# The first chunk of a two-layer decoder step: 64 small bias transfers issued in sixteen sets of four in place of one run

**Trace summary.** One profiled execution on the slowest core, in us unless ns is written; L12 is line 12 of the kernel. 1 busy time (PEld: TensorE's weight loads), 2 busy tenths in 40 slices (PEclk: granted clock), 3 DMA queues, 4 the chain that ended last, 5 costly groups with the idle time before them and its releaser, 6 DMA issues.

```text
span 2067.1 us, 27452 instructions
## 1 busy us (share of the span) xinstructions
PE 1928.1 (93%) x10556; PEld 1723.8 (83%) x10556; DVE 1140.8 (55%) x1991; ACT 901.8 (44%) x1794; POOL 634.9 (31%) x503
## 2 busy tenths in 40 slices
PE   6889998876989999999999999999999999999997
PEld 4667886555779998799899978989997898999797
DVE  8874417724476423845844293584429358442934
ACT  5764435524365312534743153474315347431532
POOL 6466672435612120322121222212121221212121
PEclk9999999988999998999999999999999999999999
DMA  7556983227757574257576725757672575767245
GB/s 258 192 212 261 304 303 135 94 92 279 266 209 271 210 296 166 102 195 275 195 287 256 250 98 193 294 189 292 244 260 103 191 295 186 296 243 264 103 181 186
DMA packets 110481, 451.01 MB, mean 218 GB/s; under 512 B 14836, under 2 KB 55060, under 8 KB 66324
## 3 DMA queue, kind: packets, MB, share of 16 engines
q1 hardware_dynamic: 110352, 449.25, 60.2%
HBM read 362.69 MB, written 86.52 MB: 217 GB/s over the span
## 4 chain that ended last, share of the span: by engine, by line
PE 65%; DVE 21%; issue 5%; ACT 4%; POOL 3%; DMA 2%; SPq 0%; POOLq 0%; DVEq 0%; ACTq 0%
PE psum L1270 56%; DVE conv_out L968 3%; PE psum L1358 2%; DVE scores L1065 2%; PE psum L1326 2%; DVE gate_tanh L1018 2%; DMA w_split<-w_cache 2%; DVE lru_or_o L999 1%; PE psum L1302 1%; POOL w_split L582 1%; PE psum L1341 1%; DVE conv_out L964 1%; DVE scores L1054 1%; DVE inv_rms L943 1%; DVE row_max_neg L1040 1%
## 5 line engine op out<-in xcount | busy, mean ns | idle before, releaser
L1270 PE MATMUL psum<-b_hi,w_split 128*128 128x384 f32 (+2 forms) x2880 | 812.6, 355 | 6.6 <-POOL b_lo L612 3.6
L1270 PE MATMUL psum<-a_hi,w_split 128*128 128x384 f32 (+2 forms) x2560 | 729.5, 359 | 37.6 <-POOL w_split L582 30.0
L1270 PEld LDWEIGHTS psum<-b_hi,w_split 128*128 128x128 f32 x2880 | 534.4, 189 | 59.9 <-issue 24.6
L1270 PEld LDWEIGHTS psum<-a_hi,w_split 128*128 128x128 f32 x2560 | 475.9, 190 | 74.2 <-POOL w_split L582 35.4
L1270 PE MATMUL psum<-b_lo,w_split 128*128 128x384 f32 (+2 forms) x1440 | 505.2, 351 | 0.0
L1270 PE MATMUL psum<-a_lo,w_split 128*128 128x384 f32 (+2 forms) x1280 | 450.1, 352 | 0.0
L591 POOL TENSOR_TENSOR square_sum<-square_sum,square 128x384 f32<-128x384 f32 (+2 forms) x140 | 155.8, 1113 | 426.8 <-ACT square L720 426.8
L1270 PEld LDWEIGHTS psum<-b_lo,w_split 128*128 128x128 f32 x1440 | 273.4, 190 | 11.8 <-issue 0.4
L1270 PEld LDWEIGHTS psum<-a_lo,w_split 128*128 128x128 f32 x1280 | 243.5, 190 | 19.4 <-issue 5.6
L601 POOL TENSOR_TENSOR gate_tanh<-gate_tanh,lru_or_o 128x384 f32<-128x384 f32 (+1 forms) x80 | 88.6, 1112 | 528.1 <-DVE gate_tanh L1018 300.1
L582 POOL TENSOR_TENSOR w_split<-w_stage,w_split 128x1024 fp32r<-128x1024 f32 x68 | 167.6, 2465 | 155.5 <-ACT w_split L713 155.4
(11 more groups left out here) (167 smaller groups left out, 2447.6 us busy)
## 6 DMA issues: line engine op xcount, KB each, us to landing
w_split<-w_cache SPq DMA_DIRECT2D x272, 1024.0 KB, 4.9
w_cache<-w_split SPq DMA_DIRECT2D x68, 1024.0 KB, 7.2
w_stage<-w_big SPq DMA_DIRECT2D x68, 512.0 KB, 5.6
w_split<-w_cache_small SPq DMA_DIRECT2D x64, 256.0 KB, 4.4
x_stage<-x SPq DMA_DIRECT2D x32, 192.0 KB, 5.5
resid<-x SPq DMA_DIRECT2D x4, 1536.0 KB, 9.8
y_out<-resid SPq DMA_DIRECT2D x3, 1536.0 KB, 10.4
w_cache_small<-w_split SPq DMA_DIRECT2D x16, 256.0 KB, 6.2
```

The costliest lines, as they stand in the source:

```text
L1270: ins = nc.tensor.matmul(bank(g, c), W[:, s, w, k, :], x[:, k, 0:tt], start=(k == 0 and n == 0), stop=(k == nk - 1 and n == 2))
```

**Old kernel.**

| | us |
|---|---|
| three timed runs: median (lowest to highest) | 2068.14 (2065.60 to 2069.61) |
| the profiled execution | 2069.04 |
| its span in the trace | 2067.1 |
| PE busy | 1928.1 (93%) |
| DVE busy | 1140.8 (55%) |
| ACT busy | 901.8 (44%) |
| POOL busy | 634.9 (31%) |

**Computes.**

```
h = x
for layer i in (0, 1):
    u = rmsnorm(h)
    y = mixer_i(u @ w_in)                       # times silu(gate), then @ w_out
    h = h + y
    h = h + sigmoid(rmsnorm(h) @ w_gate) * (p[i] @ w_proj)
out = rmsnorm(h)

# attention of the samples: keys are 128 cached ones and the 4 new ones
s = q @ k_all.T / sqrt(64) - slope * dist       # NEG_INF where a key is out of the window
p = softmax(concat([s, sink]))                  # the sink column is dropped again
o = p @ v_all
```

**Modification.** The item at block 62 is taken out. In its place a function `load_bias(i, quad)` issues the four transfers of one i and one key head, and it is called after block c's load and store in chunk 0 at c = 3, 7, 11, ..., 63, sixteen times: block 3 brings (0, 0), block 7 (0, 1), block 63 (3, 3). The first call holds the wait for `masked`. Sources, destinations and the semaphore are as before, and so is DVE's wait for all 64.

```diff
+            def load_bias(i, quad):
+
+                rows, sinks = A["bias_s"], A["vec"]
+                to, at = slice(32 * i + 8 * quad, 32 * i + 8 * quad + 8), slice(32 * quad, 32 * quad + 8)
+                if i == 0 and quad == 0:
+                    sp.wait_ge(masked.sem, masked.at(0, 1))
+                sp.dma_start(TBS[to], rows[at, :, 0:WIN]).then_inc(bias_in.sem, 16)
+                sp.dma_start(SNK[to], sinks[at, V_SINKS:V_SINKS + 2 * SG]
+                             .rearrange("p (a s) -> p a s", a=2)[:, :, 0:2]).then_inc(bias_in.sem, 16)
+                for grp in range(2):
+                    n = ST * (4 * grp + i)
+                    sp.dma_start(TBN[to, :, grp, n:n + ST], rows[at, :, WIN:SW]).then_inc(bias_in.sem, 16)
...
-                    if c == O1 + 2 and g == 0:
-
-                        sp.wait_ge(masked.sem, masked.at(0, 1))
-                        rows, sinks = A["bias_s"], A["vec"]
-                        for i in range(4):
-                            for quad in range(NKV):
...
+                    if g == 0 and c % 4 == 3 and c // 4 < 4 * NKV:
+                        load_bias(c // 4 // NKV, c // 4 % NKV)
                     if c == O1 + 4:
```

**Estimate beforehand.** The kernel was taken as bound by TensorE (PE busy 93% of the span); 29.13 us of standing still and 2.08 of slow start, together 31.2, off 2068.14 gave 2036.9, say 2037.0 us; range 2033 to 2043, 8 times in 10.

**Outcome.**

| | before | after |
|---|---|---|
| median of the timed runs, us | 2068.88 (4 runs, 2065.60 to 2070.83) | 2036.37 (4 runs, 2034.25 to 2037.60) |
| the profiled execution, us | 2069.04 | 2037.36 |
| span of the trace, us | 2067.1 | 2035.4 |

A forecast was written before the change was run, and what follows sets the result against it.

The forecast's parts named there:

- The step that carries it, the stall and its end: At block 66, first chunk: the late weight load goes out on time, PE's wait of 29.0 us ends, 31.2 us won.
- What is late next: Behind the old stall: PE leads the pace again; its other waits for split weights, 1.4 us there, stay at zero change.
- The cost of the sets: Sixteen sets at blocks 3 to 63: 2.64 us each on SP, zero cost in time, at most 5.4 us.
- the first cover: SP idles between cache store and next load, 2.72 us at the shortest, block 39, so every 2.64 us set fits.
- slow sets with a late load: Sign of a wrong forecast: first issues of every set near 1.9 us together with a late load.
- the second cover: Split weights lead PE by 8.0 us at the tightest place, so a load 1.6 us late has 6.4 us to spare.
- The rule on the cost of issuing: For the 64 issues: issuing is cheap, the delay lies in moving data, so a time near 2068; 1 in 100.
- the rival of sets on the path: At all sixteen sets: SP holds the next load back, 69.0 us come in, 31.2 go, 2105.9 us; 2 in 100.

The follow-up runs named there:

- the half run: Against the changed kernel: eight sets stay spread over blocks 3 to 31, the other eight stand in one run of 32 transfers at block 62; 2047.04 us.
- the sets of sixteen: Against the changed kernel: four sets of sixteen transfers at blocks 15, 31, 47 and 63 in place of sixteen sets of four; 2046.47 us.
- the kernel with the set first: Against the changed kernel: each set of four issued ahead of block c's own weight load, after the wait for its staging buffer; 2038.70 us.

**Why the prediction was right.**

**The step that carries it, the stall and its end: right.** 31.2 us were worked out from PE's rows, 29.13 of standing still and 2.08 of a slow start; blocks 60 to 67 became shorter by 31.21 us. The way of block 66's weights from free buffer to split was forecast at 9.1 us, or 10.8 with a sum of squares on POOL, from the longer of two landings (5.6 us); it took 437.85 - 429.88 = 8.0 us, as ACT started 4.4 us after the issue. The three-issue kernel and the half run show that the cause is the number of issues on SP behind which the load stood: the same data at the same place in 3 issues, no stall; half of the issues, 8.3 us.

**What is late next: nothing, as forecast.** The first chunk's waits for split weights went to 3.1 us, where 2.5 had been left over; without any transfer they were 3.5, so the 0.6 us are not the sets'.

**The cost of the sets: the total right, the size of a set wrong.** I took 2.64 us a set and kept 4.31 as the bound. In the trace after, thirteen of sixteen lasted 3.9 to 4.7 us and three 2.7 to 3.1, 3.9 on average. The longest, at block 43 (from 263.60 to the load at 268.35), passed the bound:

```profile
263.12 0.43 SPq L446 DMA_DIRECT2D w_cache<-w_split  x1
263.60 0.68 SPq L486 DMA_DIRECT2D bias_s<-bias_s  x1
264.32 2.01 SPq L487 DMA_DIRECT2D sinks_s<-vec  x1
266.38 1.93 SPq L491 DMA_DIRECT2D bias_s_new<-bias_s  x2
268.35 0.45 SPq L440 DMA_DIRECT2D w_stage<-w_big  x1
```

The window there was 2.79 us in the trace before (263.65 + 0.43 to 266.87), so this load, 4.8 us behind the store's end, was late by about 2 us. Two more were late by some 1.4 us, behind the sets at blocks 19 and 63. For block 63 the prediction had the window wrong: "the others have 4.3 us or more" leaves it out, as in the trace before its load stood behind the burst; in the kernel without transfers it is 2.80 us. So the first cover, SP's idle windows, did not hold everywhere, and slow sets with a late load came, which the prediction had named as a sign of being wrong. No late load reached PE, which is what the second cover, the lead (8 us at block 43), was named for; without any transfer the time is the same.

**The rule on the cost of issuing** (the Trainium skill, "DMA: Bandwidth & Descriptors", section "Issuing engines are not separate DMA queues", that it is usually small relative to the DMA): no trace here shows how long one of these small transfers takes by itself, so the rule is not tested transfer by transfer. What it led to, a time near 2068, did not come: one issue of 0.46 to 0.67 us is little beside a load of 5.6 us, but 64 in a row are not, and 3 in their place took the whole stall away.

**What was beside the mark:** the rival of sets on the path looked only at PE's lead. The trace of the sets of sixteen shows ACT's list order passing a late load on to other work before the weights themselves are missed. At sets of four it did not come to that.

**What to carry to other kernels.**

Where one queue issues everything in order, count a run of small transfers by its issues, not by its bytes, and look at what stands behind it: here 44 us of issuing for 140 KB cost 29 us of standing still, and 2 of a slow start, on an engine that never touches that data. Spreading the run cost nothing that the runs could tell as long as each piece fitted into the queue's idle time plus the shortest lead behind it; by the trace of the sets of sixteen that lead is not only that of the data loaded, but of everything that the waiting engine's list holds behind the load. Putting the transfers together did as well, and where they were already hidden it added nothing that shows.

**What the hardware showed that was not expected.**

How long SP takes to issue a small transfer depends on how closely it follows other issues. The sinks transfer, second in each set, in the changed kernel (each set 0.05 us behind a 512 KB load and a cache store of 1 MB or, at four places, 256 KB) and in the kernel with the set first (twelve of sixteen after a pause of 2.8 us or more), duration ns min/median/max:

```profile
L487 SPq DMA_DIRECT2D sinks_s<-vec x16: 458/1534/2032, 36.9 to 431.5; - x16
```

```profile
L487 SPq DMA_DIRECT2D sinks_s<-vec x16: 420/467/1495, 35.8 to 432.1; - x16
```

1534 ns against 467 at the median, for the same transfer. A set right behind the two large issues mostly lasted about 4.1 us, one after a pause 2.65, three behind a 128 KB load and a 1 MB store 3.6 to 3.8, and the one at block 23, 1.7 us after such a pair, 4.0. So neither a pause ahead of a set nor the first use (the first set of all, at block 3, lasted 2.8 us after its pause) slows it; it is slow, as a rule, when larger issues stand just ahead. That is not all: the changed kernel's sets at blocks 23, 39 and 47 stand behind the same kinds of issues and lasted only 2.7 to 3.1 us. Which issue matters, and what in the queue it holds up, no run here shows.

The slow start behind a stall goes with TensorE's granted clock. Before the change it was 1.00 (the level of 2.4 GHz) in the 10 us ahead of the long stall, fell while PE stood still, was 0.50 (1.2 GHz) over the first 4 us of matmuls (479 to 483) and 1.00 again from 483.4. In the kernel with half a run it was 0.50 as well from 456.9 to 461. The slow start cost 2.1 us behind a stall of 29 us and 2.2 us behind one of 8.3: here a stall a third as long cost as much on top.
